# Norm sums of q and k, tail transposes and the decay product placed between the weight pieces of the two z chunks of the odd input projection

## The chip, the cores and the metric

The kernel runs on one core of one Trainium2 chip. The metric is the device time of one execution in microseconds (us), from the first to the last instruction, with what the launch adds around the span. The core has TensorE (PE, with its weight loads as PEld), VectorE (DVE), ScalarE (ACT), GpSimd (POOL) and SyncE (SP), each with its own instruction stream; they meet at semaphores. Matrix products go to eight PSUM banks of 128 x 512 floats.

## What is computed

One inference step of two decoder layers for a prompt of 256 tokens and 8 sample tokens, together T = 264 columns. Layer 0 is a recurrent branch with differential attention and a dense SwiGLU; layer 1 is a gated DeltaNet and a top-2-of-8 expert SwiGLU. The change lies in the DeltaNet's input stage:

```python
proj = h @ w_in                       # 1024 -> 3072 (q, k, v) + 1024 (z) + 16 (b, a)
qkv, conv_new = causal_conv(qkv, conv_buf, conv_w)      # width 4
qkv = silu(qkv)
q = l2norm(q) * DK ** -0.5            # x * rsqrt(sum(x * x) + 1e-6), per head of 128
k = l2norm(k)
g = -exp(a_log) * softplus(a_pre + dt_bias)
o, s_new = gated_delta_chunked(q, k, v, g, beta, s0)    # needs G = cumsum(g)
o = rmsnorm(o) * silu(z)
```

The output `conv_new` (the last raw inputs of the convolution) is an output of its own.

## The kernel before, in words

Activations lie transposed: 128 features of a tile on the partitions, the 264 tokens in the free dimension. The odd input projection has 32 such tiles: 0 to 7 are q, 8 to 15 k, 16 to 23 v, 24 to 31 z (`NQ` = 24, `HC` = 8). Weights come in chunks of 512 columns, four tiles each, and a chunk in two pieces of half the contraction. f32 products are made from three products of high and low parts: ACT rounds a piece to its high part (`dense_hi`, L487), DVE or POOL makes the low part (`dense_lo`, L490; POOL's `pool_low`, L541), into a ring of three buffers. `behind(split, engine, name, n, part)` calls the split for the piece three places further on, and each split waits until the piece that used its buffer is used up (`piece_used`). So ACT's program holds, between its work on the tiles of chunk n, the high parts of pieces (n+1, 1) and (n+2, 0); from chunk 6 on these are pieces of the output projection `w_out_o`.

PE's program for the projection is `dense_pe` (L855) with `dense_chunk` (L815): the first piece for four tiles, a call `between` (here `odd_sums(n)`), the second piece for four tiles. Tile m goes to bank m % 8, and may start only when the tile eight places before has been scaled out of that bank (`pre`). DVE scales each tile (`scale_in`, L1459; z tiles at L1466), and convolves pairs of tiles (`convolve`, L1468) two steps behind. ACT makes, in the order of the tiles, the last tap and a copy of the tail (L1025, L1026), and the SiLU of the convolved tile four places before (L1018); for z tiles a SiLU (L1028).

After the projection there follow, before: the squares of q and k, which ACT makes at tile 27 (L1041, L1042); 16 norm sums on PE into 16 rows of bank 4 (L1998), which wait for the scaling of all tiles; the root on ACT (L1044); the decay product `Gt` (L1990, L1497) and its exponential `eG` (L1046); six groups of four tail transposes into banks 5 to 7 in turn (L2006), copied out by ACT (L1050) and written by three DMAs of ACT's queue (L1053 to L1055), after which POOL makes the level masks (L698 to L715); the reciprocal on DVE (L1502); 16 broadcasts of the inverse norms on PE into banks 0 to 3 in turn (L2012), each applied by DVE (L1505). Then the delta rule begins with `group_products(0)` (L2026). Every engine works in program order, so an instruction that waits holds up all that stands behind it on its engine.

Of the kernel before, what the change touches and what calls it, by code (L numbers as in the profile page):

```python
# [10 lines left out]
ACT = mybir.ActivationFunctionType  # L11
# [3 lines left out]
P = 128  # L15
CHUNK_COLS = 512
# [7 lines left out]
def program(nc, A, O):  # L24
# [4 lines left out]
    T = TP + TS  # L29
    KD = D // P  # L30
    TT = TP // P
# [13 lines left out]
    _, _, HC, DK, DV = A["state_delta_s"].shape  # L45
    QKV = A["conv_delta_w"].shape[2]
# [9 lines left out]
    with ExitStack() as ctx:  # L56
# [35 lines left out]
        def order(engine, *events):  # L92
            first = 0
            for name, count in events:
# [8 lines left out]
              ("norm2_hi", KD), ("norm2_sq", KD), ("norm2_root", 1), ("ealog", 1), ("beta", 1), ("g_absexp", 1),  # L103
              ("l2_sq", 2), ("l2_root", 1), ("eG", 1), ("dtail", QKV // CHUNK_COLS), ("s_egb", 1), ("s_qks", 1),
              ("on_sq", 1), ("on_root", 1), ("on_hi", 2), ("norm3_sq", KD), ("lg_row", 1), ("norm3_root", 1), ("htok", 6),
# [5 lines left out]
              ("scores_psum", HH), ("o_ss", 1), ("o_b", HB), ("out_e_psum", KD), ("ffn_d_psum", KD), ("dhist_psum", 1),  # L111
              ("Gt_psum", 1), ("l2_ss", 1), ("dtail_psum", QKV // CHUNK_COLS), ("l2_b", 2 * HC),
              ("s_gb", 1), ("s_qk", 1), ("iota_psum", 1), ("on_ss", 1), ("on_b", HC), ("out_o_psum", KD), ("lg_psum", 1), ("logits_psum", 1),
# [5 lines left out]
              ("mix_done", 1), ("mix_lo", 1), ("norm1_inv", 1), ("ffn_act", NF), ("wba_lo", 1), ("dhist", 1),  # L119
              ("ba_raw", 1), ("norm2_inv", 1), ("ba_rows", 1), ("Gt", 1), ("l2_inv", 1),  # L120
              ("l2_applied", 2 * HC), ("s_prod", 1), ("iota", 1), ("on_inv", 1), ("on_applied", HC), ("on_done", 2), ("on_lo", 2),
# [212 lines left out]
        def cut(o, *dims):  # L334
            return shaped(work[:, o:o + math.prod(dims)], dims)
# [18 lines left out]
        dhist = cut(TMP0 + QKV + NQ * TAIL, NQ, TS, HIST)  # L354
        hist_sum = dhist[:, :, :, 0]
        ba_row = cut(RBC2 + T + 4 * KD * HC, T)[0:2 * HC, :]
        assert RBC2 >= (HC + 8) * T and RBC2 + 2 * T + 4 * KD * HC <= INV0
# [511 lines left out]
        def _(act_e):  # L869
# [150 lines left out]
            for m in range(NQ + HC):  # L1020
# [12 lines left out]
                if m == 11:  # L1033
# [3 lines left out]
                    SC.activation(sp_t[0], sp_t[0], ACT.Exp).then_inc(sig("g_absexp"), 1)  # L1037
                if m == NQ + 3:

                    act_e.wait_ge(*at("qkv", 2 * HC))  # L1040
                    SC.activation(h_f32[:, 0], qkvT[:, 0:HC, :], ACT.Square).then_inc(sig("l2_sq"), 1)  # L1041
                    SC.activation(h_f32[:, 1], qkvT[:, HC:2 * HC, :], ACT.Square).then_inc(sig("l2_sq"), 1)  # L1042
            act_e.wait_ge(*at("l2_ss", 1))
            SC.activation(inv[0:2 * HC, 0, :], bank[4][0:2 * HC, 0:T], ACT.Sqrt, bias=eps_t[0:2 * HC, :]).then_inc(sig("l2_root"), 1)  # L1044
            act_e.wait_ge(*at("Gt", 1))
            SC.activation(eG, Gt, ACT.Exp).then_inc(sig("eG"), 1)  # L1046

            for n in range(QKV // CHUNK_COLS):
                act_e.wait_ge(*at("dtail_psum", n + 1))
                SC.activation(tail_rows[:, n * CHUNK_COLS:(n + 1) * CHUNK_COLS], bank[5 + n % 3][0:TAIL, :], ACT.Copy)\  # L1050
                  .then_inc(sig("dtail"), 1)
# [139 lines left out]
        def _(dve):  # L1191
# [290 lines left out]
            for m0 in range(0, NQ + HC, 2):  # L1482
                if m0 % 4 == 0 and m0:
                    behind(dense_lo, dve, "w_in_o", m0 // 4, 0)
                if m0 == 10:
                    take_ba()
                for m in (m0, m0 + 1):
                    scale_in(m)
                if m0 % 4 == 2 and m0 // 4 not in POOL_LOW:
                    behind(dense_lo, dve, "w_in_o", m0 // 4, 1)  # L1490
                if 2 <= m0 <= NQ:
                    convolve(m0 - 2)
                if m0 == 10:
                    gates_and_decay()

            dve.wait_ge(*at("Gt_psum", 1))
            V.tensor_copy(Gt, bank[0][:, 0:TT * HC].rearrange("p (c h) -> p c h", c=TT)).then_inc(sig("Gt"), 1)  # L1497
            dve.wait_ge(*at("eG", 1))
            link(V.tensor_tensor(bkb, beta[:, 0:TT, :], eG, ALU.mult))

            dve.wait_ge(*at("l2_root", 1))
            V.reciprocal(inv[0:2 * HC, 0, :], inv[0:2 * HC, 0, :]).then_inc(sig("l2_inv"), 1)  # L1502
            for i in range(2 * HC):
# [280 lines left out]
        def _(pe):  # L1784
# [167 lines left out]
            for q in range(NFC):  # L1952
                pe.wait_ge(*at("ffn_hi", q + 1))
                dense_chunk(pe, "ffn_wd", q, range(KD), lambda m: m, "ffn_d_psum", wait_bank if q == 0 else lambda m: None,
                            j0=q % 2 * HALF, first=q == 0, last_one=q == NFC - 1, low=("ffn_lo", q + 1))

            def odd_sums(n):
                if n == 0:
# [15 lines left out]
                if n == 1:  # L1974
                    norm_sum(pe, 2)
                if n == 2:
                    pe.wait_ge(*at("ba_rows", 1))
                    pe.wait_ge(*at("pre", 8))
                    for i, (t0, n_) in enumerate(TOK):
# [4 lines left out]
                     before=tuple((m, "ffn_added", m + 1) for m in range(4)) +  # L1984
                     ((4, "ba_raw", 1), (5, "dhist", 1), (6, "dhist", 1), (7, "ffn_added", KD), (12, "ba_read", 1)),
                     between=odd_sums, acts=(n_hi, n_lo2), norm=2)
            pe.wait_ge(*at("pre", NQ + 1))

            pe.wait_ge(*at("g", 1))
            PE.matmul(bank[0][:, 0:TT * HC], le_mask[:], g_t[:, 0:TT, :].rearrange("p c h -> p (c h)"), start=True, stop=True)\  # L1990
              .then_inc(sig("Gt_psum"), 1)

            for r, src in enumerate((h_f32[:, 0], h_f32[:, 1])):
                pe.wait_ge(*at("l2_sq", r + 1))
                pe.wait_ge(*at("pre", NQ + HC))
                for i in range(HC):
                    k = r * HC + i
                    last = PE.matmul(bank[4][0:2 * HC, 0:T], pick[:, 2 * HC - 1 - k:4 * HC - 1 - k], src[:, i, :],  # L1998
                                     start=k == 0, stop=k == 2 * HC - 1)
            last.then_inc(sig("l2_ss"), 1)  # L2000
            for n in range(QKV // CHUNK_COLS):
                if n >= 3:
                    pe.wait_ge(*at("dtail", n - 2))
                for k in range(CHUNK_COLS // P):
                    m = n * (CHUNK_COLS // P) + k
                    last = PE.transpose(bank[5 + n % 3][0:TAIL, k * P:(k + 1) * P], tailT[:, m, :], ident[:])  # L2006
                last.then_inc(sig("dtail_psum"), 1)
            pe.wait_ge(*at("l2_inv", 1))
            for i in range(2 * HC):
                if i >= 4:  # L2010
                    pe.wait_ge(*at("l2_applied", i - 3))
                PE.matmul(bank[i % 4][:, 0:T], ident[0:2 * HC, i:i + 1].broadcast_to([2 * HC, P]), inv[0:2 * HC, 0, :],  # L2012
                          start=True, stop=True).then_inc(sig("l2_b"), 1)
# [337 lines left out]
```

## Time and profile before

| | us |
|---|---|
| median of three runs | 1914.64 |
| lowest and highest of them | 1914.17, 1918.6 |
| the profiled execution | 1913.15 |
| its span in the trace | 1911.3 |
| PE busy in the span | 1755.1 (92%) |
| DVE busy | 1373.3 (72%) |
| ACT busy | 1035.8 (54%) |
| POOL busy | 122.2 (6%) |

Times in the rows below are microseconds from the start of the span. An engine counts as busy while an instruction runs on it; the idle time in square brackets is what lay ahead of a row, with the instruction that ended it as far as the trace tells. PEclk is the granted clock of TensorE as a share of 2.4 GHz; 0.50 is 1.2 GHz. In the counts of PE an f32 matmul stands twice (x32 for 16 products).

### The profile page before, as it was taken

To read this page: it belongs to the slowest core of one execution; us is meant where nothing else is said; L and a number is where in the kernel's file an instruction comes from. 1 tells how busy PE (TensorE), PEld (TensorE's weight loads), DVE (VectorE), ACT (ScalarE), POOL (GpSimd) and SP (SyncE) were. 2 spreads that over 40 slices of the span, in tenths; PEclk is the share of its full clock that TensorE was granted. 3 is DMA by queue.
4 is the path that set the end of the run, shared out by engine and by line. 5 is a ranking of instruction groups with operands and counts; after the bars stand their busy time and mean duration, and the time that the engine had idled before them with its cause. 6 is when DMAs were issued, how large, how long until landed. Compare 5 with 4: busy or idle time off the path is not lost.

```text
span 1911.3 us, 25175 instructions
## 1 busy us (share of the span) xinstructions
PE 1755.1 (92%) x9621; PEld 1488.3 (78%) x9621; DVE 1373.3 (72%) x1579; ACT 1035.8 (54%) x954; POOL 122.2 (6%) x149
## 2 busy tenths in 40 slices
PE   8957899998878767978999999999999999999997
PEld 7727799998767656557888888888888888888885
DVE  6673455446746554654888889888888898888886
ACT  5332344335552221025777777777777777776774
POOL 4021111003211000000000000000000000000000
PEclk9955899999898888579999999999999999999999
DMA  7541243553340001314998999989989999899893
GB/s 254 176 146 55 88 177 133 204 176 135 130 157 8 1 1 56 99 55 143 363 378 312 368 342 346 369 309 369 376 314 369 329 342 376 313 371 371 310 371 133
DMA packets 199098, 445.48 MB, mean 233 GB/s; under 512 B 9473, under 2 KB 20899, under 8 KB 198975
## 3 DMA queue, kind: packets, MB, share of 16 engines
q1 hardware_dynamic: 184698, 423.88, 61.4%
q0 software_dynamic: 3872, 12.85, 2.3%
q10 hardware_dynamic: 10448, 7.65, 1.3%
q8 instruction: 55, 0.90, 0.2%
q14 instruction: 25, 0.20, 0.0%
HBM read 437.28 MB, written 7.29 MB: 233 GB/s over the span
## 4 chain that ended last, share of the span: by engine, by line
PE 79%; DVE 9%; ACT 5%; PEld 2%; issue 2%; DMA 2%; POOL 1%; PEldq 0%; DVEq 0%; ACTq 0%; SPq 0%
PE bank L2239 16%; PE bank L2218 11%; PE bank L2219 11%; PE bank L2223 11%; PE bank L834 5%; PE bank L838 4%; PE bank L845 4%; PE bank L2189 2%; PE bank L2059 1%; ACT weight_hi L487 1%; PE bank L2199 1%; PE bank L2054 1%; DVE weight_lo L490 1%; PE bank L2062 1%; POOL weight_lo L541 1%
## 5 line engine op out<-in xcount | busy, mean ns | idle before, releaser
L490 DVE TENSOR_TENSOR weight_lo<-weight_ring,weight_hi 128x2048 fp32r<-128x2048 f32 (+1 forms) x352 | 797.6, 2274 | 249.6 <-ACT weight_hi L487 228.1
L487 ACT ACTIVATE weight_hi<-weight_ring 128x2048 fp32r<-128x2048 f32 (+1 forms) x358 | 680.5, 1904 | 325.9 <-PE bank L845 107.7
L2218 PE MATMUL bank<-weight_hi,h_lo 128*128 128x512 f32 x896 | 355.2, 396 | 4.2 <-DVE h_lo L1698 4.2
L2219 PE MATMUL bank<-weight_hi,h_hi 128*128 128x512 f32 x896 | 350.3, 391 | 0.0
L2223 PE MATMUL bank<-weight_lo,h_hi 128*128 128x512 f32 x896 | 240.5, 390 | 0.0
L2218 PEld LDWEIGHTS bank<-weight_hi,h_lo 128*128 128x128 f32 x896 | 168.8, 188 | 38.6 <-DVE h_lo L1698 4.5
L2223 PEld LDWEIGHTS bank<-weight_lo,h_hi 128*128 128x128 f32 x896 | 168.2, 188 | 36.0
L2219 PEld LDWEIGHTS bank<-weight_hi,h_hi 128*128 128x128 f32 x896 | 168.9, 188 | 33.9
L2239 PE MATMUL bank<-weight_hi,h_lo 128*128 128x512 f32 x448 | 120.9, 392 | 1.8 <-DVE h_lo L1703 1.8
L2239 PE MATMUL bank<-weight_lo,h_hi 128*128 128x512 f32 x448 | 120.7, 391 | 0.0
L2239 PE MATMUL bank<-weight_hi,h_hi 128*128 128x512 f32 x448 | 120.4, 391 | 0.0
L490 DVE TENSOR_TENSOR weight_lo<-work,weight_hi 128x2048 fp32r<-128x2048 f32 x48 | 109.8, 2288 | 12.6 <-ACT weight_hi L487 12.6
L834 PE MATMUL bank<-n_hi,weight_hi 128*128 128x264 f32 x608 | 103.4, 292 | 15.6 <-DVE sm L1441 7.5
L487 ACT ACTIVATE weight_hi<-work 128x2048 fp32r<-128x2048 f32 x48 | 92.2, 1920 | 26.8 <-PE bank L2223 20.4
L838 PE MATMUL bank<-n_hi,weight_lo 128*128 128x264 f32 x608 | 100.8, 289 | 3.6 <-POOL weight_lo L541 3.6
L834 PEld LDWEIGHTS bank<-n_hi,weight_hi 128*128 128x128 f32 x608 | 86.1, 193 | 19.9 <-issue 17.9
L2239 PEld LDWEIGHTS bank<-weight_hi,h_lo 128*128 128x128 f32 x448 | 83.8, 189 | 19.2 <-DVE h_lo L1703 2.1
L2239 PEld LDWEIGHTS bank<-weight_lo,h_hi 128*128 128x128 f32 x448 | 84.7, 189 | 17.8
L2239 PEld LDWEIGHTS bank<-weight_hi,h_hi 128*128 128x128 f32 x448 | 84.4, 188 | 17.7
L834 PE MATMUL bank<-h_hi,weight_hi 128*128 128x264 f32 x464 | 88.0, 295 | 8.1 <-ACT h_hi L804 5.9
L838 PEld LDWEIGHTS bank<-n_hi,weight_lo 128*128 128x128 f32 x608 | 86.0, 192 | 4.2 <-POOL weight_lo L541 4.2
L838 PE MATMUL bank<-h_hi,weight_lo 128*128 128x264 f32 x464 | 85.7, 290 | 1.5 <-DVE weight_lo L490 1.5
(464 smaller groups left out, 2234.9 us busy)
## 6 DMA issues: line engine op xcount, KB each, us to landing
weight_ring<-in_moe_wg SPq DMA_DIRECT2D x104, 1024.0 KB, 6.7
weight_ring<-in_moe_wu SPq DMA_DIRECT2D x96, 1024.0 KB, 7.0
weight_ring<-in_moe_wd SPq DMA_DIRECT2D x88, 1024.0 KB, 6.3
work<-in_moe_wd SPq DMA_DIRECT2D x24, 1024.0 KB, 7.0
weight_ring<-in_w_in_o SPq DMA_DIRECT2D x8, 2048.0 KB, 8.7
work<-in_moe_wu SPq DMA_DIRECT2D x16, 1024.0 KB, 5.9
weight_ring<-in_ffn_wg SPq DMA_DIRECT2D x5, 2048.0 KB, 7.6
weight_ring<-in_ffn_wu SPq DMA_DIRECT2D x5, 2048.0 KB, 7.6
```

Of the source, the lines that this page charges most:

```text
L487: return SC.activation(whi[:, p % SPLIT, 0:size], src, ACT.Copy).then_inc(sig("hi_done"), 1)
L490: V.tensor_tensor(wlo[:, p % SPLIT, 0:size], src, whi[:, p % SPLIT, 0:size].bitcast(F32), ALU.subtract)\
L541: GP.tensor_tensor(wlo[:, p % SPLIT, 0:size], src, whi[:, p % SPLIT, 0:size].bitcast(F32), ALU.subtract)\
L834: PE.matmul(out, hi[:, jj, cols_], a_hi[:, j0 + j, :], start=first and j == 0, stop=False)
L838: PE.matmul(out, lo[:, jj, cols_], a_hi[:, j0 + part * half + jj, :], start=False, stop=False)
L845: last = PE.matmul(out, hi[:, jj, cols_], a_lo[:, j0 + j, :], start=False, stop=last_one and j == k - 1)
L2054: last = PE.matmul(hb(LV_Y[u], h), Am[:, h, :], Tt[:, h, :], start=True, stop=True)
L2189: last = PE.matmul(bank[(7, 3)[r]][:, jj * CAP:(jj + 1) * CAP], h_tok[:, i, j * P:(j + 1) * P], sel[:, i, :], start=i == 0, stop=i == NTT - 1)
L2218: PE.matmul(out, hte_l[:, j, :], hi[:, jj, :], start=j == 0, stop=False)
L2219: PE.matmul(out, hte_h[:, j, :], hi[:, jj, :], start=False, stop=False)
L2223: last = PE.matmul(out, hte_h[:, j, :], lo[:, jj, :], start=False, stop=j == KD - 1)
L2239: last = PE.matmul(bank[5 + hf][:, :], lhs[:, c % 2, k, :], rhs[:, kk, hf * CHUNK_COLS:(hf + 1) * CHUNK_COLS], start=c == 0 and k == 0 and ...
```

## The change

ACT makes the squares of q and k at tile 20 instead of tile 27. PE makes the 16 norm sums and the first three groups of tail transposes between the two pieces of the first z chunk, the other three groups and the decay product between those of the second. The tails go to banks 5, 6, 7, 0, 1, 2, the decay product to bank 3. At tile 27 ACT copies the first three groups out and takes the root, and four new waits of PE guard banks 4 to 7 before tiles 28 to 31. DVE takes the reciprocal after scaling tile 29. The other three copies stay behind `eG`, and the broadcasts into banks 0 to 3 now wait for them and for `Gt`. The row of norms moves from `inv` to a part of `h_f32` that is free at that time. The step lists follow: `l2_inv` now comes before `Gt`, and `dtail`, `Gt_psum`, `l2_ss` and `dtail_psum` get semaphores of their own.

```diff
...
@@ -353,6 +353,10 @@
         tailT = cut(TMP0 + QKV, NQ, TAIL)
         dhist = cut(TMP0 + QKV + NQ * TAIL, NQ, TS, HIST)
         hist_sum = dhist[:, :, :, 0]
+        l2_row = h_f32[0:2 * HC, 0, 0, :]
+        NDT = QKV // CHUNK_COLS
+        DT_BANK = (5, 6, 7, 0, 1, 2)
+        assert NDT == len(DT_BANK)
         ba_row = cut(RBC2 + T + 4 * KD * HC, T)[0:2 * HC, :]
         assert RBC2 >= (HC + 8) * T and RBC2 + 2 * T + 4 * KD * HC <= INV0
         lvl = cut(TMP0, LEVELS, P)
@@ -1035,19 +1039,22 @@
                     SC.activation(beta, ba[:, :, 0:HC], ACT.Sigmoid).then_inc(sig("beta"), 1)
                     act_e.wait_ge(*at("g_abs", 1))
                     SC.activation(sp_t[0], sp_t[0], ACT.Exp).then_inc(sig("g_absexp"), 1)
-                if m == NQ + 3:
-
+                if m == 2 * HC + 4:
                     act_e.wait_ge(*at("qkv", 2 * HC))
                     SC.activation(h_f32[:, 0], qkvT[:, 0:HC, :], ACT.Square).then_inc(sig("l2_sq"), 1)
                     SC.activation(h_f32[:, 1], qkvT[:, HC:2 * HC, :], ACT.Square).then_inc(sig("l2_sq"), 1)
-            act_e.wait_ge(*at("l2_ss", 1))
-            SC.activation(inv[0:2 * HC, 0, :], bank[4][0:2 * HC, 0:T], ACT.Sqrt, bias=eps_t[0:2 * HC, :]).then_inc(sig("l2_root"), 1)
+                if m == NQ + 3:
+                    for n in range(3):
+                        act_e.wait_ge(*at("dtail_psum", n + 1))
+                        SC.activation(tail_rows[:, n * CHUNK_COLS:(n + 1) * CHUNK_COLS], bank[DT_BANK[n]][0:TAIL, :], ACT.Copy)\
+                          .then_inc(sig("dtail"), 1)
+                    act_e.wait_ge(*at("l2_ss", 1))
+                    SC.activation(l2_row, bank[4][0:2 * HC, 0:T], ACT.Sqrt, bias=eps_t[0:2 * HC, :]).then_inc(sig("l2_root"), 1)
             act_e.wait_ge(*at("Gt", 1))
             SC.activation(eG, Gt, ACT.Exp).then_inc(sig("eG"), 1)
-
-            for n in range(QKV // CHUNK_COLS):
+            for n in range(3, NDT):
                 act_e.wait_ge(*at("dtail_psum", n + 1))
-                SC.activation(tail_rows[:, n * CHUNK_COLS:(n + 1) * CHUNK_COLS], bank[5 + n % 3][0:TAIL, :], ACT.Copy)\
+                SC.activation(tail_rows[:, n * CHUNK_COLS:(n + 1) * CHUNK_COLS], bank[DT_BANK[n]][0:TAIL, :], ACT.Copy)\
                   .then_inc(sig("dtail"), 1)
             act_e.wait_ge(*at("dtail", QKV // CHUNK_COLS))
             q.dma_start(O["delta_conv_prompt"][0, 0], tail_rows[0:HIST, :]).then_inc(sig("tail_written"), 16)
@@ -1492,14 +1499,14 @@
                     convolve(m0 - 2)
                 if m0 == 10:
                     gates_and_decay()
+                if m0 == NQ + 4:
+                    dve.wait_ge(*at("l2_root", 1))
+                    V.reciprocal(l2_row, l2_row).then_inc(sig("l2_inv"), 1)
 
             dve.wait_ge(*at("Gt_psum", 1))
-            V.tensor_copy(Gt, bank[0][:, 0:TT * HC].rearrange("p (c h) -> p c h", c=TT)).then_inc(sig("Gt"), 1)
+            V.tensor_copy(Gt, bank[3][:, 0:TT * HC].rearrange("p (c h) -> p c h", c=TT)).then_inc(sig("Gt"), 1)
             dve.wait_ge(*at("eG", 1))
             link(V.tensor_tensor(bkb, beta[:, 0:TT, :], eG, ALU.mult))
-
-            dve.wait_ge(*at("l2_root", 1))
-            V.reciprocal(inv[0:2 * HC, 0, :], inv[0:2 * HC, 0, :]).then_inc(sig("l2_inv"), 1)
             for i in range(2 * HC):
                 dve.wait_ge(*at("l2_b", i + 1))
                 V.scalar_tensor_tensor(qkvT[:, i, :], qkvT[:, i, :], DK ** -0.5 if i < HC else 1.0, bank[i % 4][:, 0:T],
@@ -1954,6 +1961,14 @@
                 dense_chunk(pe, "ffn_wd", q, range(KD), lambda m: m, "ffn_d_psum", wait_bank if q == 0 else lambda m: None,
                             j0=q % 2 * HALF, first=q == 0, last_one=q == NFC - 1, low=("ffn_lo", q + 1))
 
+            def delta_tails(groups):
+                pe.wait_ge(*at("tail", NQ))
+                for n in groups:
+                    for k in range(CHUNK_COLS // P):
+                        m = n * (CHUNK_COLS // P) + k
+                        last = PE.transpose(bank[DT_BANK[n]][0:TAIL, k * P:(k + 1) * P], tailT[:, m, :], ident[:])
+                    last.then_inc(sig("dtail_psum"), 1)
+
             def odd_sums(n):
                 if n == 0:
                     pe.wait_ge(*at("ffn_added", KD))
@@ -1973,6 +1988,22 @@
                     last.then_inc(sig("ba_row_psum"), 1)
                 if n == 1:
                     norm_sum(pe, 2)
+                if n == NQ // 4:
+                    pe.wait_ge(*at("pre", NQ))
+                    for r in range(2):
+                        pe.wait_ge(*at("l2_sq", r + 1))
+                        for i in range(HC):
+                            k = r * HC + i
+                            last = PE.matmul(bank[4][0:2 * HC, 0:T], pick[:, 2 * HC - 1 - k:4 * HC - 1 - k], h_f32[:, r, i, :],
+                                             start=k == 0, stop=k == 2 * HC - 1)
+                    last.then_inc(sig("l2_ss"), 1)
+                    delta_tails(range(0, 3))
+                if n == NQ // 4 + 1:
+                    pe.wait_ge(*at("pre", NQ + 4))
+                    delta_tails(range(3, NDT))
+                    pe.wait_ge(*at("g", 1))
+                    PE.matmul(bank[3][:, 0:TT * HC], le_mask[:], g_t[:, 0:TT, :].rearrange("p c h -> p (c h)"), start=True, stop=True)\
+                      .then_inc(sig("Gt_psum"), 1)
                 if n == 2:
                     pe.wait_ge(*at("ba_rows", 1))
                     pe.wait_ge(*at("pre", 8))
@@ -1982,34 +2013,18 @@
 
             dense_pe(pe, "w_in_o", NQ + HC, "qkvz_psum", "pre",
                      before=tuple((m, "ffn_added", m + 1) for m in range(4)) +
-                     ((4, "ba_raw", 1), (5, "dhist", 1), (6, "dhist", 1), (7, "ffn_added", KD), (12, "ba_read", 1)),
+                     ((4, "ba_raw", 1), (5, "dhist", 1), (6, "dhist", 1), (7, "ffn_added", KD), (12, "ba_read", 1),
+                      (28, "l2_root", 1), (29, "dtail", 1), (30, "dtail", 2), (31, "dtail", 3)),
                      between=odd_sums, acts=(n_hi, n_lo2), norm=2)
-            pe.wait_ge(*at("pre", NQ + 1))
-
-            pe.wait_ge(*at("g", 1))
-            PE.matmul(bank[0][:, 0:TT * HC], le_mask[:], g_t[:, 0:TT, :].rearrange("p c h -> p (c h)"), start=True, stop=True)\
-              .then_inc(sig("Gt_psum"), 1)
-
-            for r, src in enumerate((h_f32[:, 0], h_f32[:, 1])):
-                pe.wait_ge(*at("l2_sq", r + 1))
-                pe.wait_ge(*at("pre", NQ + HC))
-                for i in range(HC):
-                    k = r * HC + i
-                    last = PE.matmul(bank[4][0:2 * HC, 0:T], pick[:, 2 * HC - 1 - k:4 * HC - 1 - k], src[:, i, :],
-                                     start=k == 0, stop=k == 2 * HC - 1)
-            last.then_inc(sig("l2_ss"), 1)
-            for n in range(QKV // CHUNK_COLS):
-                if n >= 3:
-                    pe.wait_ge(*at("dtail", n - 2))
-                for k in range(CHUNK_COLS // P):
-                    m = n * (CHUNK_COLS // P) + k
-                    last = PE.transpose(bank[5 + n % 3][0:TAIL, k * P:(k + 1) * P], tailT[:, m, :], ident[:])
-                last.then_inc(sig("dtail_psum"), 1)
             pe.wait_ge(*at("l2_inv", 1))
             for i in range(2 * HC):
-                if i >= 4:
+                if i < 3:
+                    pe.wait_ge(*at("dtail", i + 4))
+                elif i == 3:
+                    pe.wait_ge(*at("Gt", 1))
+                else:
                     pe.wait_ge(*at("l2_applied", i - 3))
-                PE.matmul(bank[i % 4][:, 0:T], ident[0:2 * HC, i:i + 1].broadcast_to([2 * HC, P]), inv[0:2 * HC, 0, :],
+                PE.matmul(bank[i % 4][:, 0:T], ident[0:2 * HC, i:i + 1].broadcast_to([2 * HC, P]), l2_row,
                           start=True, stop=True).then_inc(sig("l2_b"), 1)
             pe.wait_ge(*at("l2_applied", 2 * HC))
             pe.wait_ge(*at("dtail", QKV // CHUNK_COLS))
```

## Rows read from the trace of the kernel before

**Rows 1.** The chain that ended last over the end of the projection: start, us, what.

```profile
573.58 0.47 ACT work L1044
...
577.67 10.04 PE bank L2012 x32
588.22 2.08 PE bank L2026 x8
```

**Rows 2.** PE's timeline: start, us, engine, line, operation, count, [idle before, releaser].

```profile
536.52 0.66 PE L834 MATMUL bank<-n_hi,weight_hi 128*128 128x264 f32 x4
...
545.42 0.75 PE L838 MATMUL bank<-n_hi,weight_lo 128*128 128x264 f32 x4 [1.92 <-POOL weight_lo L541]
...
556.22 0.65 PE L845 MATMUL bank<-n_lo_odd,weight_hi 128*128 128x264 f32 x4
...
564.04 9.50 PE L1998 MATMUL bank<-h_f,sm 128*16 128x264 f32 x32 [6.54 <-DVE work L1466]
573.47 1.48 PE L2006 MATMUL bank<-ident,work 128*11 128x128 f32 x12
```

**Rows 3.** ACT's timeline, the same columns.

```profile
534.62 0.50 ACT L1025 ACTIVATE work<-work,cd 128x264 f32<-128x264 f32 x1
...
537.16 0.52 ACT L1025 ACTIVATE work<-work,cd 128x264 f32<-128x264 f32 x1 [1.62 <-DVE work L1464]
...
538.83 3.70 ACT L487 ACTIVATE weight_hi<-weight_ring 128x2048 fp32r<-128x2048 f32 x2
...
552.80 1.90 ACT L487 ACTIVATE weight_hi<-weight_ring 128x2048 fp32r<-128x2048 f32 x1
554.61 1.95 ACT L1041 ACTIVATE h_f<-work 128x2112 f32<-128x2112 f32 x1
...
574.07 1.28 ACT L1046 ACT_TABLE_LOAD   x1
575.36 0.22 ACT L1046 ACTIVATE sm<-sm 128x16 f32<-128x16 f32 x1
575.49 2.96 ACT L1050 ACTIVATE work<-bank 11x512 f32<-11x512 f32 x6
```

**Rows 4.** DVE's timeline, the same columns.

```profile
536.70 0.77 DVE L1464 TENSOR_TENSOR work<-bank,work 128x264 f32<-128x264 f32 x2
...
545.47 2.29 DVE L490 TENSOR_TENSOR weight_lo<-weight_ring,weight_hi 128x2048 fp32r<-128x2048 f32 x1 [5.31 <-POOL weight_lo L541]
...
551.07 0.77 DVE L1466 TENSOR_TENSOR work<-bank,work 128x264 f32<-128x264 f32 x2
...
575.82 1.79 DVE L1502 RECIPROCAL work<-work 16x264 f32<-16x264 f32 x1
578.41 4.47 DVE L1505 SCALAR_TENSOR_TENSOR work<-work,bank 128x264 f32<-128x264 f32 x10 [0.80 <-PE bank L2012]
...
586.85 0.43 DVE L1505 SCALAR_TENSOR_TENSOR work<-work,bank 128x264 f32<-128x264 f32 x1 [0.45 <-PE bank L2012]
...
590.96 0.29 DVE L1517 TENSOR_SCALAR work<-work,sm 128x128 f32<-128x128 f32 x1 [2.80 <-ACT work L1059]
```

**Rows 5.** POOL's timeline, the same columns.

```profile
540.80 4.57 POOL L541 TENSOR_TENSOR weight_lo<-weight_ring,weight_hi 128x2048 fp32r<-128x2048 f32 x1 [9.80 <-ACT weight_hi L487]
581.90 0.21 POOL L698 MEMSET causal<- 128x128 f32 x1 [36.53 <-DMA out_delta_conv_sample<-work]
...
583.95 4.59 POOL L713 TENSOR_SCALAR_AFFINE_SELECT work<-work 128x64 f32<-128x64 f32 x14
```

**Rows 6.** Stretches: from:to, length, busy of PE, PEld, DVE, ACT, POOL, PEclk, DMA.

```profile
540.00:550.00 10.00, 7.82 (x62) 7.42 (x61) 4.66 (x9) 3.90 (x6) 4.57 (x1) 1.00 0.39 137
...
564.00:573.50 9.50, 9.46 (x33) 3.56 (x34) 2.38 (x2) 3.44 (x4) 0.00 (x0) 0.76 0.62 215
...
582.00:583.00 1.00, 1.00 (x4) 0.84 (x3) 0.83 (x2) 0.00 (x0) 0.93 (x3) 0.61 0.02 8
834.00:835.00 1.00, 1.00 (x6) 0.78 (x5) 1.00 (x3) 0.00 (x0) 0.00 (x0) 0.90 0.00 0
```

More of the change, by code:

```diff
@@ L103, in program @@
               ("norm2_hi", KD), ("norm2_sq", KD), ("norm2_root", 1), ("ealog", 1), ("beta", 1), ("g_absexp", 1),
-              ("l2_sq", 2), ("l2_root", 1), ("eG", 1), ("dtail", QKV // CHUNK_COLS), ("s_egb", 1), ("s_qks", 1),
+              ("l2_sq", 2), ("l2_root", 1), ("eG", 1), ("s_egb", 1), ("s_qks", 1),
               ("on_sq", 1), ("on_root", 1), ("on_hi", 2), ("norm3_sq", KD), ("lg_row", 1), ("norm3_root", 1), ("htok", 6),
@@ L111, in program @@
               ("scores_psum", HH), ("o_ss", 1), ("o_b", HB), ("out_e_psum", KD), ("ffn_d_psum", KD), ("dhist_psum", 1),
-              ("Gt_psum", 1), ("l2_ss", 1), ("dtail_psum", QKV // CHUNK_COLS), ("l2_b", 2 * HC),
+              ("l2_b", 2 * HC),
               ("s_gb", 1), ("s_qk", 1), ("iota_psum", 1), ("on_ss", 1), ("on_b", HC), ("out_o_psum", KD), ("lg_psum", 1), ("logits_psum", 1),
@@ L119, in program @@
               ("mix_done", 1), ("mix_lo", 1), ("norm1_inv", 1), ("ffn_act", NF), ("wba_lo", 1), ("dhist", 1),
-              ("ba_raw", 1), ("norm2_inv", 1), ("ba_rows", 1), ("Gt", 1), ("l2_inv", 1),
+              ("ba_raw", 1), ("norm2_inv", 1), ("ba_rows", 1), ("l2_inv", 1), ("Gt", 1),
               ("l2_applied", 2 * HC), ("s_prod", 1), ("iota", 1), ("on_inv", 1), ("on_applied", HC), ("on_done", 2), ("on_lo", 2),
```

## The prediction

> **What bounds the kernel now.** I read the chain of waits over the end of the odd input projection first. Before the delta rule can start, it runs through one engine at a time: ACT's root of the norm sums at 573.58, PE's 16 broadcasts from 577.67 (10.04 us), and the first product of the delta rule at 588.22 [rows 1]. Then PE's timeline: the last four projection matmuls start at 556.22, PE then stands still for 6.54 us until DVE has scaled the last tiles, and does the 16 sums from 564.04 (9.50 us) [rows 2]. So some 31 us lie between the projection's end and 588.22, and the change aims at them; PE works in about 23 of them (sums, transposes, broadcasts). Next ACT's, DVE's and POOL's timelines, because a piece of weights needs ACT (high part) and then DVE or POOL (low part), in program order. Last the granted clock, stretch by stretch [rows 6]: PE's durations in this stage depend on it. I call the two halves of a weight chunk (6,0), (6,1), (7,0), (7,1), and (8,0), (8,1), (9,0) those of the output projection that ACT and DVE split ahead. The z chunks are 6 and 7 (tiles 24 to 31).
>
> **The prices.** A group of four projection matmuls takes 0.49 us: the second group of (7,0) starts at 545.42 and the last one of (7,1) at 556.22, 22 groups later [rows 2]. A half chunk has 12 groups, 5.9 us. Twelve tail transposes take 1.48 us [rows 2]. The sums took 9.5 us at a mean clock of 0.76 [rows 6], so all 16 are 7.2 at the full clock, 0.45 each. A broadcast takes 0.45 at the full clock (ten of DVE's applications follow the first ones in 4.47 us) and 0.88 at half of it (a late one lasts 0.43 after 0.45 of waiting for PE) [rows 4]. A table load is 1.28, a tail copy 0.49 (six in 2.96), a square 1.9, a high part 1.9 [rows 3], a low part 2.3 on DVE [rows 4] and 4.6 on POOL [rows 5], the root 0.47 [rows 1].
>
> **Step 1, the squares move on ACT.** They now come before tile 21, which ACT begins at 534.62, and take 2 x 1.9: until 538.4. Tiles 21, 22 and 23 follow at 0.83 each (537.16 to 538.83 holds two), until 540.9. ACT had been idle 1.62 there, so the high part of (7,0) starts 2.1 late instead of 3.8 [rows 3]. What stands behind it is moved whole, by 2.1, since each waited for the one before: POOL's low part of (7,0) from 540.80 to 542.9, DVE's low part of (7,1) from 545.47 to 547.6, the scaling of tiles 26 and 27 from 551.07 to 553.2 [rows 4, 5], and ACT's high part of (8,0) from 552.80 to 554.9 [rows 3].
>
> **Step 2, the sums and half of the tails go between (6,0) and (6,1).** PE ends (6,0) at 536.52 [rows 2] and waits for tile 23, which DVE scales until 537.47 [rows 4]. The squares of q are ready by then, those of k (538.4) before they are wanted. Sixteen sums are 7.2, until 544.7; three groups of tails make it 546.2; (6,1) ends at 552.1. So PE is some 9.5 later than before at this point; nothing hides these instructions, as PE is the busy engine. Two things are given back: the old 1.92 us stall for POOL's low part [rows 2] vanishes behind them, and at full clock the sums cost 7.2 and not 9.5. Whether the wait of 0.95 lowers the clock has bounds of 0 and 2.3 (a slow stretch such as the one at 564, step 3); I take 0, since the longer stall of 1.92 left the clock at 1.00 [rows 6], and 1.1 of the rest would be hidden in step 3, where DVE (553.2) is later than PE.
>
> **Step 3, a new wait: tile 28 needs bank 4.** The sums lie in bank 4, so PE may not begin (7,0) before ACT has read the root from it. Behind that wait all of (7,0) and (7,1) is queued on PE, and ACT reaches the root late: after the scaling of tiles 26 and 27 (553.2), four SiLUs (551.07 to 552.80 before, 1.7), the high part of (8,0) until 556.8, three tail copies (1.5, 558.2), a table load (1.28, 559.5) and the root (0.47): 560.0. PE stands from 552.1 to 560.0, 7.9 us. It then starts at the half clock (1.2 of 2.4 GHz). After the old stop of 6.54 the mean of 0.76 over 9.5 us [rows 2, 6] means 4.6 us at half rate, and 2.3 lost. The bounds are 0 (no fall) and 5.9 (all of (7,0) slow); 2.3 is from a stop of nearly this length. (7,0) ends at 560.0 + 5.9 + 2.3 = 568.2. The other tails (1.48) and the decay product (an estimate of 0.3, from two or three transposes) make 570.0, and (7,1) ends at 575.9 instead of 556.7: +19.2.
>
> What the table load costs decides part of this wait. The trace shows a load at 574.07 that lasts 1.28 and the next activation at 575.36, so nothing else is paid [rows 3]. The Trainium skill (ScalarE: Activation LUTs, What ACT_TABLE_LOAD costs) adds a drain of about 1.38 us to every load, and its section on table sets asks to batch calls by set, which speaks against a root between SiLUs; by it the root would come at 561.4, an estimate, and the sum would be 1.4 more. The measured row decides. The load back to SiLU lies under ACT's wait for (7,0) to be used, and costs nothing as long as that wait lasts.
>
> **Step 4, the end of the projection.** DVE scales tile 31 until 576.5; ACT's SiLU (0.4) ends at 576.9, its high part of (9,0) at 578.8, DVE's low part at 581.1. Only then, in program order, come the copy of the decay product, its exponential (0.2 each, 0.22 in [rows 3]), and behind that on ACT the tail copies 3 to 5; the first ends at 582.0. PE's broadcasts wait for them because banks 0 to 2 still hold those tails. The reciprocal (1.79, [rows 4]) is off the chain now: it runs between tiles 29 and 30, done by about 575.3. PE is idle from 575.9 to 582.0, another 6.1 us.
>
> **Step 5, the broadcasts.** Before, they began at the full clock, just after a stretch of busy PE, and the clock fell at about 582.2 while they ran without a gap (0.61 over the microsecond from 582); the same is seen at about 834.8 in the output norm's broadcasts of 8 rows [rows 6]. Now they begin after an idle stretch, like the sums of [rows 2], so at the half clock, and the rows show no broadcast that raises it. Sixteen at 0.88 are 14.1: 596.1, and with DVE's last application (0.43) the delta rule starts at 596.6. Bounds: all at full clock 589.6; all at half 596.6; the value is nearest to the rows named, so the upper one.
>
> **What follows.** POOL's level masks need the tails to be written out. POOL began 3.45 after the last copy (578.45 to 581.90) and was done at 588.54 [rows 3, 5]; from copies that end at 583.0 this makes 593.1, still before DVE wants the masks, 2.74 after the first product (590.96 against 588.22 [rows 1, 4]). With the broadcasts at full clock they would be late by 0.8. The three output DMAs go with the copies and nobody else waits for them. SP's loads of expert weights wait for low parts and are moved by 2 to 13 us, with the whole delta rule still ahead of their use. Nothing later changes; the start of the delta rule moves the end by as much.
>
> **The sum.** 596.6 - 588.2 = +8.4 us. The profiled execution took 1913.15 (span 1911.3), which gives 1921.6 for such an execution; the median of the runs is 1.5 higher, so I predict 1914.64 + 8.4 = 1923.0.
>
> **Rivals.**
> *A, the broadcasts regain the clock.* If a busy PE is enough, they run at half rate only for the first 4.6 us, as the sums did: 5.2 of them at 0.88, 10.8 at 0.45, DVE's last included 591.9, +3.7: 1918.3; all at full clock with the masks late +2.2: 1916.8. Against it is that the clock fell while broadcasts ran back to back, in both places [rows 6]. The Trainium skill (TensorE: Matmul & The Clock Gate, Part 1) says that sustained PE activity releases the throttle; by this rule alone A would be right, and the two rows speak against it.
> *B, faster: bank 4 is free in time.* If the root came by 552.1, (7,1) would end at 565.7 and the first late copy at 571.8. With slow broadcasts the delta rule would start at 586.4, -1.8: 1912.8; with fast ones at 579.4, -8.8: 1905.8. To gain 0.3% (5.7 us, about what a measurement can tell from no change), the root must come about 5 us earlier than I have it and the broadcasts run at full clock. Against it is that ACT works strictly in program order, with 6.8 us of its own work between the scaling of tile 27 and the root [rows 3].
> *C, later still.* The load's drain (+1.4), a lowered clock in the sums (+0.5 after what DVE hides) and a longer slow start of (7,0) (+0.5): +10.8, 1925.4.
> *D, it doesn't do what it says.* The work is made inside the chunks but hides nothing, and the waits it brings are as long as those it takes away: +-3 us, 1914.6. This needs the stall of step 3 to be some 5 us shorter than worked out.
>
> **How the numbers follow.** Forecast 0.62 (1920.5 to 1925), C 0.09, A 0.15, D 0.06, B 0.08 (0.05 of it a gain that can be told). Slower by over 0.3%: forecast and C, 0.71. Within: A, D and 0.03 of B, 0.24. Faster: 0.05. The range takes in C with a margin of 1.6 us, and A down to 1916: 1916 to 1927.
>
> **What would show it.** Squares near 534.6 on ACT; sums from about 537.5 at full clock; PE idle for about 8 us before tile 28, released by the root's line; a table load ahead of the root and one ahead of tile 28's SiLU; the projection's end near 576; PE idle for about 6 us until a tail copy; broadcasts 0.88 apart; the delta rule's first product near 596.6. I am wrong if the wait before tile 28 is under 5 us, or if DVE's applications follow each other at 0.45 throughout.

## The result and the profile after

| | before | after |
|---|---|---|
| median, us (12 runs each, in turns) | 1913.59 | 1920.47 |
| lowest and highest | 1908.31, 1918.6 | 1917.84, 1926.41 |
| profiled execution | 1913.15 | 1923.79 |
| its span | 1911.3 | 1921.9 |

The ratio is 1.0045 with an interval of 1.003 to 1.0059: the change costs some 8.6 us, with an interval of 5.7 to 11.3. A loss of 8.4 was forecast. The means of the runs lie 8.5 apart, the medians 6.9, as the runs of before lie in two groups (four from 1908.3 to 1909.5, eight from 1912.1 to 1918.6).

In the profiled execution of after, the half chunk (6,0) already begins 1.02 us later than in that of before, and PE is through with its matmuls at 537.55 (the last group starts at 537.06 and takes 0.49) instead of 536.52. This lies upstream of the change. A time of after that is compared with a forecast is therefore first made smaller by 1.03. In the program after, the sums are L1997, the tails L1969, the decay product L2005, the broadcasts L2027, the first products of the delta rule L2041.

PE's timeline of after, with the columns of [rows 2]:

```profile
538.55 7.29 PE L1997 MATMUL bank<-h_f,sm 128*16 128x264 f32 x32 [0.84 <-DVE work L1471]
545.78 1.48 PE L1969 MATMUL bank<-ident,work 128*11 128x128 f32 x12
...
552.44 0.65 PE L849 MATMUL bank<-n_lo_odd,weight_hi 128*128 128x264 f32 x4
560.96 1.22 PE L838 MATMUL bank<-n_hi,weight_hi 128*128 128x264 f32 x4 [7.87 <-ACT h_f L1052]
...
569.57 1.47 PE L1969 MATMUL bank<-ident,work 128*11 128x128 f32 x12
570.88 0.29 PE L2005 MATMUL bank<-sm,le_mask 128*128 128x16 f32 x2
571.02 0.73 PE L838 MATMUL bank<-n_hi,weight_hi 128*128 128x264 f32 x4
...
576.45 0.65 PE L849 MATMUL bank<-n_lo_odd,weight_hi 128*128 128x264 f32 x4
583.10 14.41 PE L2027 MATMUL bank<-h_f,ident 16*128 16x264 f32 x32 [6.00 <-ACT work L1057]
598.04 2.08 PE L2041 MATMUL bank<-le_mask,sm 128*128 128x128 f32 x8 [0.52 <-DVE work L1512]
```

The work in the chunks is done as planned: sums and first tails in 8.5 us (538.55 to 547.01) without a gap. But the one stop of 6.54 in [rows 2] has become two, of 7.87 (until ACT's root) and of 6.00 (until ACT's copy of the fourth tail group), and the broadcasts take 14.41 instead of 10.04 [rows 1]. ACT's timeline around both stops:

```profile
541.82 3.69 ACT L491 ACTIVATE weight_hi<-weight_ring 128x2048 fp32r<-128x2048 f32 x2
...
555.76 1.89 ACT L491 ACTIVATE weight_hi<-weight_ring 128x2048 fp32r<-128x2048 f32 x1
557.56 1.52 ACT L1049 ACTIVATE work<-bank 11x512 f32<-11x512 f32 x3
559.10 1.28 ACT L1052 ACT_TABLE_LOAD   x1
560.39 0.47 ACT L1052 ACTIVATE h_f<-bank,eps_t 16x264 f32<-16x264 f32 x1
...
577.93 1.89 ACT L491 ACTIVATE weight_hi<-weight_ring 128x2048 fp32r<-128x2048 f32 x1
...
582.27 0.22 ACT L1054 ACTIVATE sm<-sm 128x16 f32<-128x16 f32 x1 [1.14 <-DVE sm L1507]
582.39 1.52 ACT L1057 ACTIVATE work<-bank 11x512 f32<-11x512 f32 x3
```

The sums are ready at 545.8, but ACT takes their root at 560.39, behind its work for tiles 24 to 27, a high part, three copies and a table load. At the end, the copies wait behind `eG` (L1054), which waits for DVE's copy of the decay product (L1507), which DVE makes behind its low part of (9,0):

```profile
579.86 2.29 DVE L494 TENSOR_TENSOR weight_lo<-weight_ring,weight_hi 128x2048 fp32r<-128x2048 f32 x1 [2.29 <-ACT weight_hi L491]
582.07 0.17 DVE L1507 COPY sm<-bank 128x16 f32<-128x16 f32 x1
...
589.63 0.43 DVE L1512 SCALAR_TENSOR_TENSOR work<-work,bank 128x264 f32<-128x264 f32 x1 [0.45 <-PE bank L2027]
```

The last of these rows is one of 14 alike: DVE waits 0.45 for PE ahead of each, so every broadcast takes 0.88. The stretches, with the columns of [rows 6], show the clock:

```profile
538.50:545.80 7.30, 7.25 (x33) 3.04 (x34) 2.72 (x7) 7.02 (x12) 2.01 (x1) 1.00 0.44 169
...
561.00:566.00 5.00, 5.00 (x23) 5.00 (x24) 0.00 (x0) 0.00 (x0) 0.00 (x0) 0.50 0.63 210
566.00:567.00 1.00, 1.00 (x6) 1.00 (x6) 0.00 (x0) 0.00 (x0) 0.00 (x0) 0.52 0.00 0
567.00:568.00 1.00, 1.00 (x11) 1.00 (x10) 0.00 (x0) 0.00 (x0) 0.00 (x0) 1.00 0.00 0
...
583.00:598.00 15.00, 14.41 (x32) 10.46 (x32) 6.86 (x16) 0.91 (x2) 6.40 (x24) 0.50 0.27 94
```

The sums ran at 2.4 GHz. After the first stop the clock stayed at 1.2 GHz for 6 us and then rose to 2.4; after the second it did not rise in 15 us, though PE was busy in 14.41 of them.

### The profile page after: what moved, and what is told of

The parts are those of the page before. It is cut to its first block, busy times and chain, and to the rows that moved or that the text cites. A ratio compares the mean times of both kernels' runs of the same rounds, so it can differ in the third digit from the quotient of the medians.

```text
span 1921.9 us, 25179 instructions
## 1 busy us (share of the span) xinstructions
PE 1755.9 (91%) x9621; PEld 1491.7 (78%) x9621; DVE 1373.3 (71%) x1579; ACT 1036.6 (54%) x955; POOL 119.6 (6%) x149
## 3 DMA queue, kind: packets, MB, share of 16 engines
HBM read 437.28 MB, written 7.29 MB: 231 GB/s over the span
## 4 chain that ended last, share of the span: by engine, by line
PE 79%; DVE 9%; ACT 5%; PEld 2%; issue 2%; DMA 2%; POOL 1%; PEldq 0%; DVEq 0%; ACTq 0%; SPq 0%
PE bank L2254 16%; PE bank L2233 11%; PE bank L2234 11%; PE bank L2238 11%; PE bank L838 5%; PE bank L842 5%; PE bank L849 5%; PE bank L2204 2%; PE bank L2074 1%; ACT weight_hi L491 1%; PE bank L2214 1%; PE bank L2069 1%; DVE weight_lo L494 1%; PE bank L2077 1%; POOL weight_lo L545 1%
```

## The experiments

The theory: three things make the loss, and each can be removed alone. These are the root's place on ACT (first stop), the place of copies 3 to 5 behind `eG` and DVE's low part (second stop), and the broadcasts of 16 rows, which don't raise the clock. Rivals: the stops only uncover other waits behind them, and the clock is low merely because of the idle time ahead. The measure in the traces is M, from the start of the sums to the first product of the delta rule. In after it is 598.04 - 538.55 = 59.5 us. All ratios are to the kernel before.

**The root earlier.** Edit to the kernel after; the old block at tile 27 goes:

```diff
                     behind(dense_hi, act_e, "w_in_o", m // 4, 0)
+                if m == NQ:
+                    for n in range(3):
+                        act_e.wait_ge(*at("dtail_psum", n + 1))
+                        SC.activation(tail_rows[:, n * CHUNK_COLS:(n + 1) * CHUNK_COLS], bank[DT_BANK[n]][0:TAIL, :], ACT.Copy)\
+                          .then_inc(sig("dtail"), 1)
+                    act_e.wait_ge(*at("l2_ss", 1))
+                    SC.activation(l2_row, bank[4][0:2 * HC, 0:T], ACT.Sqrt, bias=eps_t[0:2 * HC, :]).then_inc(sig("l2_root"), 1)
                 act_e.wait_ge(*at("pre", m + 1))
```

> The changed kernel with one move: ACT copies the first three tail groups out and takes the root at tile 24 instead of tile 27, ahead of its wait for the scaling of tile 24, where it stands idle. The stage is measured from the start of (6,0) to the first product of the delta rule: 58.3 us in the kernel before, 67.1 in the changed one. Theory (the wait before tile 28 costs its 7.9 us and the slow start behind it 2.3): PE goes on to tile 28 without a stop and at full clock, the stage takes about 57, -10 against the changed kernel, and the broadcasts still run at half clock behind an idle stretch of 6 us. Rival (PE is held by ACT's and DVE's split of the output projection's weights anyway, the wait is covered): the stage stays at 64 or more. The root's copies late in place would also show: if the load of the SiLU table were on the path, tile 24's SiLU would move and (8,0) with it.

Measured: ratio 0.9997 (0.9981 to 1.0014), M = 587.40 - 538.21 = 49.2, so 10.3 less. PE's timeline, then ACT's:

```profile
553.00 0.72 PE L838 MATMUL bank<-n_hi,weight_hi 128*128 128x264 f32 x4 [0.26 <-issue]
...
572.47 14.41 PE L2027 MATMUL bank<-h_f,ident 16*128 16x264 f32 x32 [6.00 <-ACT work L1057]
587.40 2.08 PE L2041 MATMUL bank<-le_mask,sm 128*128 128x128 f32 x8 [0.52 <-DVE work L1512]
```

```profile
547.63 1.28 ACT L1033 ACT_TABLE_LOAD   x1
548.93 0.47 ACT L1033 ACTIVATE h_f<-bank,eps_t 16x264 f32<-16x264 f32 x1
549.42 1.28 ACT L1039 ACT_TABLE_LOAD   x1
550.71 0.43 ACT L1039 ACTIVATE work<-work 128x264 f32<-128x264 f32 x1
```

The first stop is gone, slow start and all, and nothing else became late: both table loads lie in ACT's idle time. The second stop and the slow broadcasts are the same to the hundredth. So taking away the first stop alone makes up for the whole loss, and without it the change still gains nothing that can be told.

**The late copies earlier.** Copies 3 to 5 and their DMAs go to ACT's tile 28. On DVE, `Gt` and the applications go ahead of the low part of (9,0), and `bkb` behind it:

```diff
+                if m == NQ + 4:
+                    for n in range(3, NDT):
+                        act_e.wait_ge(*at("dtail_psum", n + 1))
+                        SC.activation(tail_rows[:, n * CHUNK_COLS:(n + 1) * CHUNK_COLS], bank[DT_BANK[n]][0:TAIL, :], ACT.Copy)\
+                          .then_inc(sig("dtail"), 1)
...
-                if m0 % 4 == 2 and m0 // 4 not in POOL_LOW:
+                if m0 % 4 == 2 and m0 // 4 not in POOL_LOW and m0 < NQ + 6:
                     behind(dense_lo, dve, "w_in_o", m0 // 4, 1)
...
-            dve.wait_ge(*at("eG", 1))
-            link(V.tensor_tensor(bkb, beta[:, 0:TT, :], eG, ALU.mult))
             for i in range(2 * HC):
...
+            behind(dense_lo, dve, "w_in_o", NQC - 1, 1)
+            dve.wait_ge(*at("eG", 1))
+            link(V.tensor_tensor(bkb, beta[:, 0:TT, :], eG, ALU.mult))
```

> The changed kernel with the other wait taken away alone: ACT copies tail groups 3 to 5 (and issues their output DMAs) at tile 28, and DVE copies the decay product and applies the norms before it splits (9,0). So the broadcasts may follow the projection's last matmul at once. Theory: they start right behind it, at full clock, fall to half after some 5 us as in the kernel before, and take 10 instead of 14.4; with the idle stretch of 6 gone the stage takes about 56.6, -10.4 against the changed kernel's 67.1. Rival (broadcasts of 16 rows run at half clock wherever they stand): they take 14.4, the stage 61.

Measured: ratio 0.9993 (0.9981 to 1.0006), M = 586.02 - 536.03 = 50.0, 9.5 less. PE's timeline, and the stretches:

```profile
557.80 1.22 PE L838 MATMUL bank<-n_hi,weight_hi 128*128 128x264 f32 x4 [7.24 <-ACT h_f L1061]
...
573.87 11.63 PE L2029 MATMUL bank<-h_f,ident 16*128 16x264 f32 x32 [0.26 <-issue]
```

```profile
574.00:576.00 2.00, 2.00 (x10) 1.66 (x11) 1.53 (x6) 1.88 (x2) 1.85 (x11) 1.00 0.69 255
576.00:578.00 2.00, 2.00 (x8) 1.56 (x7) 1.59 (x4) 1.84 (x3) 1.93 (x7) 0.68 0.20 79
578.00:586.00 8.00, 7.50 (x18) 5.06 (x16) 3.95 (x11) 0.00 (x0) 1.66 (x7) 0.50 0.00 2
```

The second stop is gone and the first one stays. The broadcasts begin at full clock right behind the projection, but the clock falls while they run without a gap: after 2.9 us here (0.68 over 576 to 578 puts the fall at 576.7), where [rows 6] with the start in [rows 1] have 4.5. So they take 11.63, not the 10 that I expected.

**Broadcasts from 128 rows.** The same result, from the whole column of the identity and the whole tile (rows 16 to 127 meet zeros):

```diff
-                PE.matmul(bank[i % 4][:, 0:T], ident[0:2 * HC, i:i + 1].broadcast_to([2 * HC, P]), l2_row,
+                PE.matmul(bank[i % 4][:, 0:T], ident[:, i:i + 1].broadcast_to([P, P]), h_f32[:, 0, 0, :],
```

> The changed kernel with broadcasts that use all 128 rows: the whole identity column against the whole 128-partition tile, whose other rows meet zeros. Same number of matmuls and columns. Theory (broadcasts of 16 rows don't raise the clock, it isn't the idle stretch alone): they start at half clock, the clock rises after about 4.6 us as in the sums, and they take 9.5 instead of 14.4; stage about 62. Rival (the idle stretch sets the clock, and short matmuls with a weight load each can't raise it): no change, 67.1.

Measured: ratio 1.002 (1.0001 to 1.0038), M = 590.96 - 537.00 = 54.0, 5.5 less. PE's timeline, and the stretches:

```profile
581.16 9.28 PE L2027 MATMUL bank<-h_f,ident 128*128 128x264 f32 x32 [6.00 <-ACT work L1057]
590.96 1.16 PE L2041 MATMUL bank<-le_mask,sm 128*128 128x128 f32 x8 [0.52 <-DVE work L1512]
```

```profile
583.00:585.00 2.00, 2.00 (x6) 1.53 (x5) 0.86 (x2) 0.00 (x0) 0.00 (x0) 0.50 1.04 401
585.00:586.00 1.00, 1.00 (x6) 0.87 (x5) 0.85 (x2) 0.00 (x0) 0.00 (x0) 0.97 0.54 180
586.00:590.00 4.00, 4.00 (x19) 3.42 (x19) 3.86 (x10) 0.00 (x0) 3.74 (x16) 1.00 0.01 2
```

With the same idle 6.00 ahead, the same count of matmuls and columns, and PE just as busy, the clock rises after some 4 us, and the delta rule begins at full clock as well (1.16 instead of 2.08). The idle time alone is no longer an explanation: between these two runs the rows made the difference.

**Root and copies together.** The edits of the first and the second experiment, nothing else.

> Both moves together: root at tile 24, late tail copies at tile 28, decay product and norms ahead of (9,0). Theory: both waits gone, no stop between (6,1) and the broadcasts; projection's last matmul at about 35.7 from the start of (6,0), broadcasts 10 at full and then half clock, stage about 46.4: -20.7 against the changed kernel, -11.9 against the kernel before (about 1902 where that has 1914). Rival (the two waits hide each other, or ACT's split of (8,1) comes in between): 52 or more.

Measured: ratio 0.9957 (0.9938 to 0.9976), 8.2 us faster than before; M = 580.01 - 538.51 = 41.5, 18.0 less. PE's timeline, and a stretch:

```profile
567.03 12.46 PE L2029 MATMUL bank<-h_f,ident 16*128 16x264 f32 x32 [0.26 <-issue]
```

```profile
568.00:570.00 2.00, 2.00 (x8) 1.58 (x7) 1.62 (x5) 1.98 (x2) 1.93 (x7) 0.76 0.50 187
```

Both stops are gone. The gain falls 2.7 short of what I expected, by the broadcasts: their clock falls after some 2 us this time. When it falls varies from one execution to the next; why was not settled.

**All three edits.**

> Root at tile 24, late tail copies at tile 28, norms applied ahead of (9,0), and broadcasts of 128 rows. From the first norm sum to the first product of the delta rule the changed kernel takes 59.5 us, with both moves 41.5, of it 12.5 of broadcasts. Theory (the three losses are separate: wait before tile 28, wait for the tail copies, half clock in the broadcasts): broadcasts 7.2, so 36.3, -23 against the changed kernel, and some -15 against the kernel before (about 1895 to 1899 where that has 1910 to 1914). Rival (without the idle stretches the masks of POOL or DVE's split become the bound): 39 or more.

Measured: 1898.81 against 1911.61, ratio 0.9925 (0.9903 to 0.9946), some 14.3 us faster than before; M = 573.79 - 537.37 = 36.4. PE's timeline, a stretch, and DVE's timeline:

```profile
552.17 0.72 PE L838 MATMUL bank<-n_hi,weight_hi 128*128 128x264 f32 x4 [0.26 <-issue]
...
565.92 7.36 PE L2029 MATMUL bank<-h_f,ident 128*128 128x264 f32 x32 [0.29 <-issue]
573.79 1.16 PE L2043 MATMUL bank<-le_mask,sm 128*128 128x128 f32 x8 [0.52 <-DVE work L1511]
```

```profile
566.00:573.00 7.00, 7.00 (x32) 5.88 (x32) 6.32 (x17) 3.72 (x4) 5.68 (x23) 1.00 0.23 88
```

```profile
566.64 7.10 DVE L1511 SCALAR_TENSOR_TENSOR work<-work,bank 128x264 f32<-128x264 f32 x16 [0.46 <-PE bank L2029]
```

The full clock lasts through all broadcasts, and DVE's 16 applications follow each other. This version beats both kernels. So 128 rows change the clock of the broadcasts both with an idle stretch ahead (9.28 us instead of 14.41) and without one (7.36 instead of 12.46). The parts against the kernel after, in us (the ratios taken at 1913.6, after being 1.0045):

| edit | M in the trace | by the ratios |
|---|---|---|
| root earlier | -10.3 | -9.2 |
| late copies earlier | -9.5 | -10.0 |
| 128 rows | -5.5 | -4.8 |
| root and copies | -18.0 | -16.8 |
| all three | -23.1 | -23.0 |

M and the timed runs agree within 1.2 us, and each ratio is only known to some 2.5 to 4 us; within that, nothing of what M gains is seen to be given back later.

**Two parts alone on the kernel before.** First only the squares go from tile 27 to tile 20 of ACT; then only the broadcasts are made from 128 rows, with the norms kept in the first tile of `h_f32`.

```diff
-                if m == NQ + 3:
+                if m == 2 * HC + 4:
```

> The kernel before with step 1 alone: the squares of q and k at tile 20 instead of tile 27, nothing else. Theory of the prediction's step 1: the high part of (7,0) is 2.1 late, and as PE has no sums to do in between, its 1.92 us stall for POOL's low part of (7,0) grows to 4; the projection ends 2.1 later; the split of (8,1) no longer waits for the squares, so the norm sums begin at about 562.5 instead of 564.0, behind a shorter stop. In all -1.5 to -4 against the kernel before. Rival (the squares at tile 20 hold up the convolution and with it the rest): +2.

```diff
-                PE.matmul(bank[i % 4][:, 0:T], ident[0:2 * HC, i:i + 1].broadcast_to([2 * HC, P]), inv[0:2 * HC, 0, :],
+                PE.matmul(bank[i % 4][:, 0:T], ident[:, i:i + 1].broadcast_to([P, P]), h_f32[:, 0, 0, :],
```

> The kernel before with broadcasts of 128 rows (the row of norms in the same tile as in the changed kernel, else the same). Theory (the 16 rows made the clock fall while the broadcasts ran): no fall, 7.2 instead of 10.0, and the first products of the delta rule at full clock: about -3 to -4. Rival (the clock falls whatever the rows, since each matmul has a weight load of its own): 10.0 as before, no change.

Measured: the squares alone 1.0009 (0.9994 to 1.0024), the rows alone 1.0002 (0.9985 to 1.0018): neither can be told from before. In us the intervals are -1.1 to +4.6 and -2.9 to +3.4, so the timed runs show neither gain that I expected, and with the squares they don't exclude the rival's +2. PE's timeline with the squares early and a stretch of it, then PE's and DVE's timelines with 128 rows:

```profile
545.30 0.75 PE L838 MATMUL bank<-n_hi,weight_lo 128*128 128x264 f32 x4 [2.44 <-POOL weight_lo L541]
...
560.61 7.28 PE L1998 MATMUL bank<-h_f,sm 128*16 128x264 f32 x32 [1.72 <-DVE work L1466]
...
582.46 2.08 PE L2026 MATMUL bank<-le_mask,sm 128*128 128x128 f32 x8 [0.52 <-DVE work L1505]
```

```profile
540.00:550.00 10.00, 7.30 (x46) 6.92 (x45) 4.61 (x8) 3.79 (x6) 4.55 (x1) 0.83 0.34 121
```

```profile
578.22 7.39 PE L2012 MATMUL bank<-h_f,ident 128*128 128x264 f32 x32
586.13 1.16 PE L2026 MATMUL bank<-le_mask,sm 128*128 128x128 f32 x8 [0.52 <-DVE work L1505]
```

```profile
589.18 0.28 DVE L1517 TENSOR_SCALAR work<-work,sm 128x128 f32<-128x128 f32 x1 [3.10 <-POOL work L713]
```

With the squares early, the stop ahead of the sums shrinks from 6.54 to 1.72 and the sums keep the full clock (7.28 instead of 9.50), as the theory has it. The stall for POOL's low part of (7,0) grew as well, though to 2.44 and not to 4, and behind it PE ran at half clock until 549.35 (0.83 over 540 to 550, where [rows 6] have 1.00 behind a stall of 1.92). Even so, the stretch from the end of (6,1) to the first product is 5.1 us shorter in this trace (541.73 to 582.46, against 542.35 to 588.22), and its span is 4.9 us shorter (1906.4). This execution is one of the two fastest of its ten (1908.28), and the timed runs as a whole don't show the gain; where it goes in the other executions stays open. With 128 rows the broadcasts take 7.39 instead of 10.04. But they begin 0.55 later than in [rows 1], and then DVE waits for POOL's level masks, released by L713, and not for ACT as in [rows 4]. Its step comes at 589.18, 25.05 after the start of the sums (564.13); before, it was 26.92 (590.96 - 564.04). The 1.9 us that are left are within the interval. So a gain of the rows can be told in the timed runs of the kernel after (4.8 us, above), but not in those of the kernel before.

## Why the prediction was right, step by step

Sign, size and mechanism held, with small errors that point in opposite directions. Times of after, made smaller by 1.03, against those forecast (durations stand as measured; the end of a group of projection matmuls is its start and 0.49, as in the forecast):

| | forecast | measured (times - 1.03) |
|---|---|---|
| high part of (7,0) on ACT | 540.9 | 540.8 |
| wait for tile 23 ahead of the sums | 0.95 | 1.00 (0.84 in the row) |
| sums | 7.2 | 7.29 |
| high part of (8,0) on ACT | 554.9 | 554.7 |
| (7,0) starts | 560.0 | 559.9 |
| projection ends | 575.9 | 575.9 |
| first broadcast | 582.0 | 582.1 |
| broadcasts | 14.1 | 14.41 |
| first product of the delta rule | 596.6 | 597.0 |

**Step 1** held: what stands behind the squares on ACT moved by about 2.0 (the high part of (7,0) from 538.83 to 540.8), not by 3.8, as the idle 1.62 of [rows 3] took the rest.

**Step 2** held, in the choice between its bounds too: the wait for tile 23 didn't lower the clock (1.00 over the sums). The reason given for that choice, that a longer stall of 1.92 had left the clock at 1.00, was weaker than it looked. In the same trace of before, farther upstream, a stall of 1.27 is followed by groups at half clock, 0.88 apart from 518.01 to 520.65:

```profile
516.65 0.75 PE L838 MATMUL bank<-n_hi,weight_lo 128*128 128x264 f32 x4 [1.27 <-POOL weight_lo L541]
...
518.89 1.08 PE L838 MATMUL bank<-n_hi,weight_lo 128*128 128x264 f32 x4
```

So the choice came out right, but its reason would not have carried it; that part was luck.

**Step 3** had the wait to a tenth. The slow start is the term that was off: 2.3 was forecast, taken over from the sums. The clock was low for 6 us and not 4.6, and (7,0) took from 560.96 to 569.57, 8.6 instead of 8.2 us. It differs between executions: behind nearly the same stop, 7.88, the version with broadcasts from 128 rows did (7,0) in 8.2 (559.41 to 567.62). Against that, the second tails and the decay product took 1.45 (569.57 to 571.02) instead of 1.8, so the two errors cancel and the end of the projection came out as forecast. The table load cost what [rows 3] say: 1.28 from 559.10, and the root follows at 560.39. The Trainium skill (ScalarE: Activation LUTs, What ACT_TABLE_LOAD costs) adds a drain of about 1.38 us to each load; no load in these rows shows one.

**Step 4** held: the order eG, Gt, low part of (9,0) set the second stop, 6.00 in the row for 6.1.

**Step 5** took the upper end of 589.6 to 596.6, and that decided the result. Sixteen broadcasts at half clock lasted 14.41 instead of 14.1, since the pace of 0.88 doesn't hold for the first one, which DVE takes up 1.33 after its start (584.43). The prediction had rows for the slow end of its bounds, but no reason; that the 16 rows are the reason came out of the experiments. The masks were not late: POOL's last piece begins at 590.04 and takes 4.57, until 594.6, and DVE's first step on the products comes at 600.78, still 2.74 after the first product.

**The sum** was +8.4. The stage itself, from the end of (6,0), took 598.04 - 537.55 = 60.5 instead of 588.22 - 536.52 = 51.7: +8.8. The span of the profiled execution grew by 10.6: 1.0 upstream, 8.8 here, and 0.8 farther behind that I didn't follow. The runs have +8.6. That these agree to 0.2 is luck, as the interval is 5.7 to 11.3. The forecast of 1923.0 lies 2.5 above the median: 1.0 because it started from 1914.64, where 12 runs of the kernel before have 1913.59, and 1.5 because the medians lie only 6.9 apart.

**The rivals.** A fell: the broadcasts did not regain the clock (0.50 over 15 us). What it forecast came with another shape: with 128 rows the first product came at 590.96, 54.0 after the sums. A's 591.9 was 54.4 after sums at 537.5. So A was right in size, and only its condition was wrong, "a busy PE is enough". The Trainium skill (TensorE: Matmul & The Clock Gate, Part 1) says that activity of PE releases the throttle of its clock; the 15 us of 16-row broadcasts at 1.2 GHz disagree, those of 128 rows agree. B was the right answer to another kernel: with the root in time and slow broadcasts it gave -1.8, and the experiment has -0.6 (-3.6 to +2.7). Its fast case of -8.8 was too small for the version with all three edits, which has -14.3, because B left the second stop where it was. Of C's terms only the longer slow start came, 0.4 for 0.5; there was no drain and no lowered clock in the sums. (C's 0.5 for the latter was too small by step 2's own figures: 2.3 less the 1.1 that DVE hides is 1.2.) D would have needed a first stop 5 us shorter than the 7.87 measured.

## What to carry to other kernels

Work that is moved into a gap of one engine takes its banks with it: ask who must read the bank before its next owner may write, and where that reader stands in its own program; here a root that stood some 11 us too late on ACT (560.39, against 548.93 in the first experiment) cost some 10 us, more than the whole loss. Reprice each stop with the clock that follows it: stops of 6 to 8 us cost 2.3 to 2.8 more us of slow start here, and behind the stop ahead of the 16-row broadcasts the clock did not come back before they ended. Where short contractions stand on the path, try the same product over all 128 rows, the spare ones meeting zeros.

## What the runs showed of the hardware

The rows that a matmul uses mattered to the clock, at equal counts and columns. Sixteen f32 broadcasts of 16 rows stayed at 1.2 GHz for 15 us in the kernel after, and lost 2.4 GHz while PE was busy throughout in four other traces: after 4.5 us in before, 2.9 with the late copies earlier, 2.0 with root and copies, and 4.7 with the squares alone. The same broadcasts with 128 rows rose to 2.4 GHz after some 4 us, and kept it in the version with all three edits (1.00 over 566 to 573). The sums, with 128 rows and only 16 columns of weights, kept it too (1.00). Sizes between 16 and 128 rows were not run.

A short stall of PE can also be followed by half clock, but isn't always: 1.27 at 516.65 in before was, 1.89 at 531.17 with the root earlier was, and 1.92 at 545.42 in before was not. What decides between them was not settled.
